# x transposed in two loads of four parts instead of four loads of two

## The edit

`GROUPS` is the list of loads in order, each with the units that it brings. Before, the first eight loads are x 0-1, lora 0-1, x 2-3, lora 2-3, and so on: 512 KB with rows of 4 KB for x, 672 KB with rows of 5.25 KB for lora. After, the first six are x 0-3, lora 0-1, lora 2-3, x 4-7, lora 4-5, lora 6-7, where an x load has 1 MB and rows of 8 KB. The tables in HBM are laid out from the same list, so every load stays one contiguous block. The places, the order in which they are left, and what the engines compute follow from the list; the order of splits and matmuls is the same.

```diff
-GROUPS = [[[(kind, k), (kind, k + 1)]] for k in range(0, KD, 2) for kind in ("x", "lora")]
+GROUPS = []
+for _k in range(0, KD, 4):
+    GROUPS += [[[("x", _k + _i) for _i in range(4)]], [[("lora", _k), ("lora", _k + 1)]], [[("lora", _k + 2), ("lora", _k + 3)]]]
```

## What the kernel has to compute

```python
D_MODEL, SEQ, Q_LORA, KV_LORA, MLA_ROPE, DIL_WIDTH, D_FF = 1024, 512, 384, 256, 32, 512, 4096

proj = x @ w_in                      # x is 512 x 1024, float32
q_a, kv_a, k_r, qkv_d, gates = jnp.split(proj, SPLITS, axis=-1)
y_a = mla_attention(q_a, kv_a, k_r, g_q_a, w_uq, g_kv_a, w_ukv) @ w_o_mla
o_b = dilated_attention(qkv_d[:, :, 0], qkv_d[:, :, 1], qkv_d[:, :, 2])
y_b = o_b.reshape(B, S, DIL_WIDTH) @ w_o_dil
g = jax.nn.sigmoid(gates.reshape(B, S, N_BRANCH, D) + b_gate)
mixed = (g[:, :, 0] * y_a + g[:, :, 1] * y_b) @ w_out
h = layer_norm(ALPHA * x + mixed, ln1_g, ln1_b)
f = jnp.square(jax.nn.relu(h @ w_ff1)) @ w_ff2
return layer_norm(ALPHA * h + f, ln2_g, ln2_b)
```

## Where the time went without the edit

| | before |
|---|---|
| time, median of 2 runs | 205.43 us (205.23 to 205.63) |
| time of the profiled execution | 205.63 us |
| its span on the slowest core | 203.4 us (cores 201.1 to 203.4) |
| TensorE busy | 186.2 us, 92% |
| VectorE, ScalarE, GpSimd busy | 72.3, 72.7, 46.1 us |
| loads by SyncE's queue | 63.94 MB |
| mean rate over the span | 316 GB/s |

### One profiled run, no edit

How to read it: one execution, slowest core, us unless ns; L and a number is a source line. 1 busy time by engine, 2 the same in 40 slices (tenths; PEclk the granted TensorE clock), 3 DMA queues, 4 the chain that set the end, 5 groups by cost and what they waited for, 6 DMA issues and landing times.

```text
span 203.4 us, 2890 instructions; the slowest of 8 cores (201.1 to 203.4 us)
## 1 busy us (share of the span) xinstructions
PE 186.2 (92%) x1167; PEld 117.2 (58%) x1167; DVE 72.3 (36%) x135; ACT 72.7 (36%) x142; POOL 46.1 (23%) x48
## 2 busy tenths in 40 slices
PE   5489999999999799999999989989999999997771
PEld 1189998889999686654453344323333346664441
DVE  0298796986767433505510131323000000000014
ACT  2377689445647455633641340040211211000000
POOL 2025999999082004400000000000000000000000
PEclk9999999999999999999999999969999999999998
DMA  5999999999999999999999999999999999999811
GB/s 149 265 313 323 343 346 323 349 337 342 342 343 342 340 348 333 320 329 354 324 346 332 348 345 335 353 332 325 343 345 340 356 338 316 330 351 332 311 43 52
DMA packets 10254, 64.27 MB, mean 316 GB/s; under 512 B 1273, under 2 KB 1657, under 8 KB 3330
## 3 DMA queue, kind: packets, MB, share of 16 engines
q1 hardware_dynamic: 9952, 63.94, 93.2%
q10 hardware_dynamic: 290, 0.15, 0.3%
HBM read 63.83 MB, written 0.26 MB: 315 GB/s over the span
## 4 chain that ended last, share of the span: by engine, by line
PE 71%; DMA 21%; DVE 4%; ACT 1%; issue 1%; DVEq 0%; SPq 0%; ACTq 0%
PE bank L961 28%; PE bank L1005 26%; DMA raw_loads<-in_w 17%; DMA raw_loads<-in_xw 4%; PE bank L956 3%; DVE weight_parts L730 2%; PE bank L1180 2%; PE bank L1055 2%; PE bank L1154 2%; PE bank L1164 2%; ACT weight_parts L532 1%; PE bank L1201 1%; PE bank L1222 1%; PE bank L1258 1%; PE bank L1150 1%
## 5 line engine op out<-in xcount | busy, mean ns | idle before, releaser
L730 DVE TENSOR_TENSOR weight_parts<-raw_loads,weight_parts 128x1024 fp32r<-128x1024 f32 (+2 forms) x25 | 31.3, 1276 | 10.1 <-ACT weight_parts L532 9.9
L961 PE MATMUL bank<-weight_parts,x_t 128*128 128x288 f32 (+1 forms) x168 | 31.3, 343 | 0.0
L961 PEld LDWEIGHTS bank<-weight_parts,x_t 128*128 128x128 f32 x168 | 28.1, 197 | 2.7
L532 ACT ACTIVATE weight_parts<-raw_loads 128x1024 fp32r<-128x1024 f32 (+2 forms) x25 | 23.0, 938 | 14.0 <-DMA raw_loads<-in_xw 5.9
L865 DVE BATCH_NORM_STATS2 bn_statistics<-bank 128x6 f32<-128x256 f32 x2 | 0.9, 432 | 57.8 <-PE bank L1055 57.8
L961 PE MATMUL bank<-x_t,weight_parts 128*128 128x384 f32 x96 | 18.1, 337 | 0.0
L1005 PE MATMUL bank<-raw_loads,h_t 128*64 128x512 f32 x80 | 18.1, 595 | 0.0
L961 PEld LDWEIGHTS bank<-x_t,weight_parts 128*128 128x128 f32 x96 | 17.1, 188 | 0.7
L649 ACT ACTIVATE deviation<-deviation,eps 128x1 f32<-128x1 f32 x2 | 0.6, 294 | 40.1 <-DVE deviation L873 40.1
L1005 PE MATMUL bank<-raw_loads,x_own 128*64 128x512 f32 x64 | 14.9, 597 | 0.0
L956 PE MATMUL bank<-weight_parts,x_own_parts 128*128 128x384 f32 (+1 forms) x32 | 9.9, 392 | 3.5 <-DVE weight_parts L730 3.5
(11 more groups left out here) (185 smaller groups left out, 258.8 us busy)
## 6 DMA issues: line engine op xcount, KB each, us to landing
raw_loads<-in_w SPq DMA_DIRECT2D x32, 1024.0 KB, 21.4
late_raw_loads_of_ring<-in_w SPq DMA_DIRECT2D x12, 1024.0 KB, 25.1
late_raw_loads_of_x<-in_w SPq DMA_DIRECT2D x4, 1024.0 KB, 21.9
late_raw_loads_of_values<-in_w SPq DMA_DIRECT2D x4, 1024.0 KB, 26.5
raw_loads<-in_xw SPq DMA_DIRECT2D x4, 672.0 KB, 12.5
raw_loads<-in_xw SPq DMA_DIRECT2D x4, 512.0 KB, 10.8
late_raw_loads_of_keys<-in_w SPq DMA_DIRECT2D x2, 1024.0 KB, 23.1
raw_loads<-in_w SPq DMA_DIRECT2D x1, 768.0 KB, 22.1
```

The source lines that it names most:

```text
L532: ins = nc.scalar.activation(high, src, copy)
L730: nc.vector.tensor_tensor(dst, src, high.bitcast(F32), ALU.subtract).then_inc(signal, 1)
L961: ins = nc.tensor.matmul(out_, stationary(s), moving(m), start=first and n == 0, stop=last and n == 2)
```

## Forecast, written ahead of the run

The prediction took the load stream's volume over its rate as the bound, TensorE close behind. A stream ending 0.6 us earlier, less 0.2 us for closer waits, made a 0.4 us gain: 205.0 us, range 203.9 to 206.7 us.

## Measured

About level: a run takes 0.35% more time than it did.

The changed kernel takes 206.30 us (median of 43 runs) where the kernel before takes 205.62 us (42 runs). The ratio is 1.0035, with a 95% interval of 1.0025 to 1.0046: 0.7 us slower, small but measured. The profiled execution took 206.69 us, its slowest core 204.5 us (cores 201.6 to 204.5), against 205.63 and 203.4 us before.

The account below looks back on a forecast made before the run.

Parts of the forecast that it names:

- The volume over the rate sets the end, with TensorE close behind.: At the end: the last transfer, queued for 34.86 us, lands at 193.82 us; TensorE loses 2.9 us to transfers there.
- TensorE starts about 2.0 us later.: At the first matmul: 0.52 MB more x ahead of the first weights moves TensorE's start from 10.89 to near 12.9 us.
- This shift only eats into the 2.9 us of waiting at the end.: At the end: TensorE's shift of some 2.0 us leaves about 0.9 us of the 2.9 us of waiting.
- 8 KB rows give back 0.6 us.: In the x loads: 2.1 MB in longer rows regain a third of 1.8 us, so the stream ends 0.6 us earlier.
- a loss of 0.2 us: At the end: closer waits cost 0.2 us, taken off the stream's 0.6 us.
- A lower clock, or TensorE more than 2.9 us late, as the way to slower.: Longer idle before the first matmul lowers the clock, or unchanged rate and late TensorE set the limit: about 207.0 us; no own chance.
- 207.0 us: Whole kernel: the time forecast for the strongest way to slower, by a lower clock or TensorE as the limit.
- within 2%: Whole kernel: chance 0.97 of a time within 2%, against 0.01 for faster and 0.02 for slower by over 2%.
- a gain of 0.4 us: Whole kernel: 0.6 us from the stream less 0.2 us for closer waits at the end.

## Review

### Why the prediction missed

The change costs 0.7 us on the chip of the first comparison, called the first chip here. Its main cause, as far as a size is measured, lies at the very end: 0.33 us, about half, are spent behind all loads and matmuls. From SyncE's last branch to the end of its drain, near the end of its program, it takes 0.47 us instead of 0.14 us. This stands in all 32 cores of the four kernels traced with the changed loads and in none of the 56 cores of the seven others, on the first chip and on a second one alike. Why the drain comes later is not shown.

The rest, some 0.4 us, is most likely the stream of loads running partly dry near 75 us, because the places for the next loads come free too late. With four parts of x ahead of the first weights, TensorE starts 1.3 us later (11.62 instead of 10.28 us, mean of eight cores) and finishes the dqk projection 1.7 us later; SyncE issues the first load into the place left by x_t, the buffer of x transposed, at 73.12 instead of 71.45 us. The loads issued until then bring 23.9 MB and end near 75 us. The DMA share from 74 to 76 us falls from 1.00 to 0.86, and by 84 us the stream is 0.33 MB behind, 1.0 us at 340 GB/s. That is read from the trace of the changed kernel. How much of it reaches the end is not measured: the last transfer that TensorE waits for lands 0.63 us later in the slowest core and no later in the mean of eight (192.78 and 192.77 us). That a long dry stretch there costs time was shown by itself, on another chip: with that one issue held by 4.6 us in the kernel before and TensorE untouched, the stream stood for 2.1 us and the kernel became 1.8 us slower (ratio 1.0087, 1.0053 to 1.0121). With the issue held by 2.1 us the stream lost 0.2 MB and no time was measurably lost (1.0002, 0.9981 to 1.0023).

Point by point:

- *The volume over the rate sets the end, with TensorE close behind.* Right in the main. Before and after, the chain of waits of the slowest core goes through a transfer near the end, landing at 193.82 and 194.45 us. It is not the last transfer, as the prediction had it, but the last that TensorE waits for. What follows it was taken as fixed, and it grew by 0.33 us.
- *TensorE starts about 2.0 us later.* Right in kind, 1.3 us in size; the dqk projection ends 1.7 us later. It held that all of TensorE's work moves.
- *This shift only eats into the 2.9 us of waiting at the end.* This step is incomplete. The waits for the last loads did shrink, from 2.2 to 4.1 us to at most 2.7 us. But TensorE's shift also moved the moments at which places come free. The prediction took the stream as full because it had been full before, and never asked how long its queue would last while no place came free. The trace of the kernel before had it: SyncE issues nothing for 4.9 us before 71.56 us, and of the 23.9 MB issued by then the last packet starts at 74.6 us. With TensorE made 1.7 us later behind the dqk projection instead, where the place of x_t is not held up, the time was unchanged on another chip (ratio 0.9999, 0.9970 to 1.0029); and the smallest of the waits at the end on the first chip, 2.2 us, is more than 1.7 us too. So lateness by itself is not the cost.
- *8 KB rows give back 0.6 us.* This is the step that failed and turned the sign: without it the prediction's own sum is a loss of 0.2 us. By 20 us, with all but the last of x and of the first weights moved, the kernels had brought 5.37 and 5.39 MB, which is under 0.1 us. The 239 to 265 GB/s at the start were not the price of 4 KB rows; both kernels have such rates there. By 66 us they had moved 21.11 and 21.16 MB, so neither the rows nor the layout of x costs anything up to there. With x 4 to 7 alone in one load the ratio was 0.9993 (0.9969 to 1.0017) on the other chip. The Trainium skill, page "DMA: Bandwidth & Descriptors", section "Specifications", puts the smallest transfer for the full rate at 512 B; by that, rows of 4 KB and 8 KB should do alike, and the trace agrees (5.37 and 5.39 MB by 20 us). It would have taken the 0.6 us out of the sum.
- *A lower clock, or TensorE more than 2.9 us late, as the way to slower.* The clock did fall to half for some us at the start in four of eight cores after, in two before. But over 42 executions of the changed kernel (336 spans of a core) the correlation of a core's span with its mean granted clock is 0.03. It is not what makes a core slow. Its 207.0 us lies 0.7 us above the time measured, and was for other mechanisms than those that the traces show.

The range of 203.9 to 206.7 us held the 206.3 us, and "within 2%" was right; the direction was not: a gain of 0.4 us was forecast, a loss of 0.7 us came. That the range held the time is in part luck, as half of the loss came from a place where the prediction had no term.

The dry stream has a condition, and it was met only on the first chip. Where the kernel before takes 209.5 us, its stream runs at 335 GB/s instead of 342, the 23.9 MB last until 76 us, and the changed kernel is not measurably slower (ratio 1.0005, 0.9977 to 1.0032), though TensorE is as late there. When 1.05 MB of weights ahead of that point were left out of the changed kernel, worth 3.1 us, only 1.0 us was won (0.2 to 1.9), and the share from 74 to 76 us was 0.74; but its stream was already 0.26 MB behind at 66 us. What stays open: no run isolated either part of the 0.7 us on the first chip itself, and none changed the end of SyncE's program alone. Freeing the place 2.9 us earlier in the changed kernel gave a full stream but no gain (ratio 1.0017, 0.9987 to 1.0046); it was tried only where little was lost, and it brought TensorE a gap of 2.0 us, half the clock behind it, and a start of the output projection 2.1 us later.

### What to carry to other kernels

In a kernel bound by its stream of loads, add up the bytes that can be issued before the next buffer comes free, divide by the rate, and compare with the time at which that buffer is free; where the two are within 1 or 2 us, the work that frees the buffer can be on the critical path, however much that engine waits at the end. Putting bulk ahead of the first small load delays every later release, so it has to earn more than that. Expect a change that wins bytes ahead of such a point to win less than their time unless the release moves as well. Where a difference is under 1 us, compare the traces to their last instruction, and compare the mean of all cores: here half of the difference lay behind the last matmul, where no wait for data shows it.

### What the runs showed of the hardware

- The same kernel took 205.6 us in the first comparison and 209.3 to 209.5 us in the later ones, by that on another chip; the steady rate was 342 and 335 GB/s. Whether the change costs a measurable time went with it. The Trainium skill, page "HBM Reference", section "Specifications (TRN2)", states about 358 GB/s for a core whose neighbour streams too; the measured rates lie 4 to 6% below.
- After one issue that was about 4.6 us late, the issue at 77.32 us showed in the windows only later: 49 GB/s from 78 to 80 us and 356 GB/s from 80 to 82 us. In this core no packet starts from 77.8 to 79.7 us, so the first packet of the late load comes 2.4 us behind its issue. A release has to lead the end of the queue by some 2 us, an estimate from this: 71.45 us was in time for a queue that ends near 75 us, 73.12 us was not.
- SyncE's last branch and drain take 0.14 us in seven kernels and 0.47 us in the four whose x comes in two loads of four parts, though both orders run the same two instructions there.
- One idle gap of 2.0 us in TensorE, with little work around it, was followed by half the granted clock in the slowest core (0.61 and 0.53 in two stretches of 2 us), and a drop within the same 8 us in every other core.
